# VectorE's mask moved behind the sums, outputs and evacuations of the same attention unit

**Profiler page.** How to read it: one execution, slowest core, us unless ns; L and a number is a source line. 1 busy time by engine, 2 the same in 40 slices (tenths; PEclk the granted TensorE clock), 3 DMA queues, 4 the chain that set the end, 5 groups by cost and what they waited for, 6 DMA issues and landing times.

```text
span 1927.8 us, 33278 instructions; the slowest of 8 cores (1911.0 to 1927.8 us)
## 1 busy us (share of the span) xinstructions
PE 1670.4 (87%) x11056; PEld 802.2 (42%) x11056; DVE 1238.5 (64%) x1971; ACT 809.6 (42%) x1067; POOL 593.7 (31%) x663
## 2 busy tenths in 40 slices
PE   3899988989898726999989989979989989989995
PEld 1344444545455502444444434334434434434442
DVE  0244445656566713894994994994994994995882
ACT  0355555656566712551451451441442442432440
POOL 1000000000001004453453453453462552553524
PEclk9899998989897956999999999999999999999997
DMA  9486945858672184431430531430531431431411
GB/s 142 82 153 128 141 149 139 183 135 190 153 165 89 51 229 93 175 132 38 181 131 23 197 113 42 175 132 33 186 109 55 178 118 53 159 116 45 153 66 44
DMA packets 99943, 235.04 MB, mean 122 GB/s; under 512 B 22336, under 2 KB 70592, under 8 KB 84288
## 3 DMA queue, kind: packets, MB, share of 16 engines
q1 hardware_dynamic: 62368, 186.78, 28.7%
q0 software_dynamic: 27488, 33.56, 12.9%
q10 hardware_dynamic: 9920, 12.59, 2.5%
HBM read 228.70 MB, written 49.28 MB: 144 GB/s over the span
## 4 chain that ended last, share of the span: by engine, by line
PE 52%; DVE 21%; issue 15%; ACT 4%; DMA 3%; POOL 1%; ACTq 1%; DVEq 1%; another core or an unknown queue 0%; SPq 0%; POOLq 0%
PE pall L618 16%; PE pall L604 12%; PE pall L545 6%; PE pall L482 5%; PE pall L514 4%; PE pall L494 4%; DVE sb_ys L878 4%; DVE sb_ys L868 3%; DVE sb_ys L865 3%; PE pall L584 3%; ACT sb_pt L671 3%; DVE sb_ys L875 2%; DVE sb_xr L840 2%; PE pall L477 2%; DMA sb_w_in_bf<-w_in 2%
## 5 line engine op out<-in xcount | busy, mean ns | idle before, releaser
L604 PE MATMUL pall<-sb_hT,sb_wu 128*128 128x512 bf16 x2816 | 643.2, 386 | 54.8 <-DVE sb_ys L878 53.4
L739 ACT ACTIVATE sb_ys<-pall,sb_cst 128x512 f32<-128x512 f32 x352 | 254.4, 773 | 476.6 <-PE pall L604 458.6
L604 PEld LDWEIGHTS pall<-sb_hT,sb_wu 128*128 128x128 bf16 x2816 | 276.3, 99 | 402.9 <-issue 94.0
L671 ACT ACTIVATE sb_pt<-pall 128x1024 bf16<-128x1024 f32 (+1 forms) x236 | 236.7, 1015 | 173.6 <-PE pall L514 157.2
L618 PE MATMUL pall<-sb_wd,sb_gT 128*128 128x512 bf16 x1408 | 305.2, 379 | 0.0
L956 POOL TENSOR_TENSOR sb_gT<-sb_ys 128x512 bf16<-128x512 f32 x176 | 192.0, 1091 | 221.8 <-ACT sb_ys L711 111.4
L979 POOL TENSOR_TENSOR sb_xr<-sb_xr,sb_gb 128x1024 f32<-128x1024 f32 x64 | 150.9, 2357 | 212.4 <-DVE sb_xr L855 212.4
L791 DVE TENSOR_TENSOR sb_pt<-sb_pt,sb_tabB 128x1024 bf16<-128x1024 bf16 (+1 forms) x172 | 121.6, 708 | 131.9 <-ACT sb_pt L671 131.6
L618 PEld LDWEIGHTS pall<-sb_wd,sb_gT 128*128 128x128 bf16 x1408 | 137.5, 98 | 164.4
L711 ACT ACTIVATE sb_ys<-sb_ys 128x512 f32<-128x512 f32 x176 | 110.7, 629 | 199.2 <-DVE sb_ys L875 198.8
L584 PE MATMUL pall<-sb_wo_bf,sb_at 128*128 128x512 bf16 x512 | 136.5, 415 | 49.3 <-DVE sb_xr L843 48.2
(11 more groups left out here) (73 smaller groups left out, 1611.6 us busy)
## 6 DMA issues: line engine op xcount, KB each, us to landing
sb_wu<-wup_d SPq DMA_DIRECT2D x88, 1024.0 KB, 4.9
sb_xb<-x_d SPq DMA_DIRECT2D x24, 1024.0 KB, 7.9
sb_xr<-x SPq DMA_DIRECT2D x32, 512.0 KB, 6.6
y<-sb_xr SPq DMA_DIRECT2D x32, 512.0 KB, 3.0
wup_d<-w_up POOLq DMA_DIRECT2D x11, 1024.0 KB, 21.3
sb_xb<-xT POOLq DMA_DIRECT2D x8, 1024.0 KB, 17.7
x_d<-sb_xb SPq DMA_DIRECT2D x8, 1024.0 KB, 7.2
accT_d<-sb_oT SPq DMA_DIRECT2D x64, 128.0 KB, 4.2
```

The costliest lines, as they stand in the source:

```text
L604: mm = pe.matmul(pall[:, pair_banks(u)[half], :], lhsT=wu[k % NWU][:, kc, off + half * 128:off + half * 128 + 128], rhs=hT[t % 2][:, kc, : ...
L671: act.activation(out=pt[i % NPT][:, :, lo:512], in_=pall[:, SLOT_BANK[("S", i)]:SLOT_BANK[("S", i)] + 2, lo:512], func=AF.Exp, scale=0.125 ...
L739: act.activation(out=ys[n % NY][:, half, 0:TT], in_=pall[:, pair_banks(PAIRS_T * t + i)[half], :], func=AF.Identity, scale=col(C_CW + cc * ...
```

**Starting point.**

| what | value |
|---|---|
| median of 3 runs | 1926.9 us |
| profiled execution | 1929.3 us, span of its slowest core 1927.8 us |
| TensorE busy | 1670.4 us (87%) |
| VectorE busy | 1238.5 us (64%) |
| ScalarE busy | 809.6 us (42%) |
| mask products on VectorE (L791), first 670 us | 234, 163.9 us busy, 220.0 us idle before them for the exponential |
| evacuations of Q (L780) | 48, mean 687 ns |
| copies (L801) and sums (L812) | 32 and 60, mean 1029 and 682 ns |
| normalised outputs (L824) | 62, mean 684 ns |

**Task.**

```python
proj = h @ w_in
qa, ka, va, qb, kb, vb = split(proj)
oa = rms_norm(mixer_a(qa, ka, va, sinks_a), norm_a_g)   # window of 128 keys, 8 heads
ob = rms_norm(mixer_b(qb, kb, vb), norm_b_g)            # dilated: (128,1), (512,4), (2048,16)
h = layer_norm(ALPHA * h + concat(oa, ob) @ w_o, ln1_g, ln1_b)
u = causal_dwconv(h @ w_up, conv_w, conv_b)
h = layer_norm(ALPHA * h + (gelu(u[gate]) * u[val]) @ w_down, ln2_g, ln2_b)
```

**Modification.** The step of a unit now leaves the mask out, and it is added where the step has ended: behind V of an earlier unit and behind the sums, evacuations and outputs that are due in this step. In mixer B it comes behind the Q projections that follow the step too. V and S keep their order; only VectorE has work of kind M, and so only its queue changes.

```diff
@@ attention_order, step(u)
         if u < len(UNITS):
             seq.append(("S", u))
-            seq.append(("M", u))
         while state["v"] <= min(u - lag, len(UNITS) - 1):
...
             if a_after[u] == n:
                 step(u)
+                seq.append(("M", u))
     first = sum(1 for n in a_after if n < NP)
     for u in range(first, len(UNITS) + 6):
         step(u)
         seq.extend(("Q", k) for k in range(NQ) if Q_AFTER[k] == u)
+        if u < len(UNITS):
+            seq.append(("M", u))
     return seq
```

**Forecast.** TensorE was taken to set the pace in the first 670 us, with about 37 us of its waits for VectorE to win. Gains of 9, 5, 3 and 2 us less 4 charged: 1926.9 - 19 + 4 = 1912 us, range 1897 to 1928.

**Outcome.** Run time went down by 1.4%.

The kernel after took 1903.4 us (median), against 1926.9 us before. The ratio is 0.9857, with a 95% interval of 0.9839 to 0.9874, so it became 1.3 to 1.6% faster. Ratios here compare undisturbed executions only; a median over all executions, as the 1903.4 us are (1900.8 over the undisturbed ones), can lie above them. The profiled executions last 1902.9 us after and 1927.8 us before on the slowest core. The slowest core hides a part: the mean span of the eight cores went from 1921.1 to 1889.7 us, by 31.4 us.

The account below looks back on a forecast made before the run.

Parts of the forecast that it names:

- 15 us net: Whole kernel: 19 us won less 4 us charged, from 1926.9 to 1912 us.
- the term of 9 us: Three turns between head pairs: TensorE's 5.39 us stop shrinks as the sum comes early, about 3 us each, 9 in all.
- The clock: Attention part: TensorE's clock falls less after shorter stops, some 2 us won.
- The steady tiles: Forecast's term for masks that now come straight behind their exponential: 3 us won.
- the count of what could be won: First 670 us: TensorE's waits for VectorE (masks 15.3, sums 14.7, outputs 8.1, evacuations 7.2 us), about 37 us without the start wait.
- Outputs and evacuations elsewhere: TensorE's waits for normalised outputs (8.1 us) and evacuations (7.2): about 5 us won, since other inputs come little earlier.
- The mask behind the projections: Behind each projection (1.90 us of TensorE), 48 masks come 1 to 3 us later, mostly within slack; 4 us charged.
- The strongest way to the other side: Slack too short behind 48 projections, TensorE waits about 0.7 us at each, turn gains pass into ScalarE waits; about 1945 us.
- two units of slack: Behind the projections: slack that mostly absorbs masks coming 1 to 3 us later.

**Why the prediction came out right, and where its sum was off.**

The forecast was 1912 us within 1897 to 1928, and 1903.4 us was measured. It had counted 15 us net; the medians show 23.5, the ratio 24 to 31. The mean span of the eight cores fell by 31.4 us, twice the forecast. Stages below are means over the cores, between the same two score products of TensorE, so that they hold the same work in every kernel.

**The main cause** is that a sum or an evacuation no longer stands in VectorE's queue behind a mask whose exponential isn't done. With masks moved behind sums and evacuations alone, in mixer B alone and still ahead of the projections' evacuations, the kernel took 0.9865 of the time before; the whole change took 0.9857. The turns to the next head pair, with the 12 units of stride 16 that follow, got 13.2 us shorter, and the tiles of the last pair 5.9.

**The turns: right in mechanism, the term of 9 us somewhat high.** The forecast gave 3 us for each of the three, because TensorE stood up to 5.4 us for a sum that waited behind a mask, and would meet the late exponential again. With just three masks moved, one at each turn, these stages went from 109.8 to 100.4 us and the kernel to 0.9951 of the time. Of these 9.4 us 6.1 are idle time of TensorE.

**The clock: right, and put too low.** The forecast gave 2 us because TensorE's clock would fall less after shorter stops. With the three masks moved, TensorE was busy 88.1 us at the turns instead of 91.4 with the same matmuls, and its clock stood at the lower level (granted 0.50, 1.2 GHz) for 32.6 us instead of 44.4. With the whole change it was 88.7 and 30.7 us. This is some 3 us. With only the logarithm moved the turns got longer, by 4.6 us, and so did the time at the lower level, to 53.9 us.

**The steady tiles: the term that was most mis-sized.** The forecast gave 3 us, "of masks that now come straight behind their exponential". The last pair's tiles alone gave 5.9. The three pairs with projections between their tiles gave 6.4 us with the mask kept ahead of those projections' evacuations (180.8 to 174.4, without the waits for x). The step that failed was the count of what could be won: it took only the time in which TensorE waits for VectorE. ScalarE also waited, 27.9 us in 26 waits, for a sum that its logarithm needs, and its next exponentials stood behind the logarithm. TensorE then waited under other names: in the last pair 5.4 us for masks and 4.8 for exponentials before, and 3.4 for masks after. With mask and sum in the old order and only the logarithm one unit later, the last tiles went from 48.2 to 42.8 us, of 42.3 with the whole change, which shows the cause there. In the tiles with projections the same edit gave only 1.3 us, where masks behind sums gave 4.0; what gives the rest is open. ScalarE had little to spare in the last pair: it was busy 63.7 of the 80.0 us from 570 to 650 us in the kernel after.

The Trainium skill, page "Perfetto Trace Analysis", section "Optimization Strategy", advises to look at the gaps of the engine one tunes for and ask which semaphore they wait for. This case agrees for the turns, and shows where to go on: from the mask that TensorE waited for to the exponential, and from there to the sum that ScalarE waited 27.9 us for.

**Outputs and evacuations elsewhere: right in kind, less than half of what came.** The forecast gave 5 us. Mixer A's long stage got 5.9 us shorter, where TensorE's waits for outputs fell from 8.1 to 1.8 us, and the units of stride 16 of the first pair of mixer B 2.6 us. The turns gained 3.8 us beyond the three masks. The change in mixer A alone gave all of the 5.9 us and 0.9968 of the time.

**The mask behind the projections: right.** It was charged with 4 us. With the mask kept ahead of the projections' evacuations, the kernel took 0.9824 of the time before instead of 0.9857, and the tiles of three pairs 174.4 us instead of 178.5, 4.1 us less. The strongest way to the other side, 0.7 us at each of 48 projections with the gains of the turns lost, did not come: two units of slack nearly cover the delay. Its sum was off too: 48 times 0.7 in place of the 4 us charged, and 9 us lost, make about 1951 us and not 1945.

**What the slowest core kept, and the luck in the total.** The terms were short by about half, and the measured time lies nearer to the forecast than they do because the time is that of the slowest core. Its span fell by 24.9 us and not by 31.4. On that core the tiles with projections took 60.9, 65.2 and 65.1 us, where a pair that nothing held up needed 59.4 to 59.7, and TensorE waited 8.2 us for reloaded x. Without these reloads every core had 59.4 to 59.8 us, which shows the cause of the long tiles. Their price is not settled: that kernel took 2 us less than the whole change by the times and 6 us less by the ratios.

**What to carry to other kernels.**

In an engine's queue, work whose inputs are ready belongs ahead of work that waits for a fresh result of another engine. In this kernel three such swaps were worth 9 us, but putting the mask behind a wait for TensorE, 48 times, cost 4. Count a late result on every engine that waits for it: the wait of ScalarE, which was not the busiest, held up the exponentials that TensorE needed. A few moved instructions at one place tell more about such a sum than the whole change does. And cut stages where the pacing engine does the same work in both kernels: cut at the instructions that were moved, 5 us of the turns' gain here looked like gain of the tiles.

**What the runs showed of the hardware that was not expected.**

The score products of the r16 units take 1.15 us for eight matmuls, those of stride 4 take 0.64 us, and it isn't the clock. Kernel after, TensorE's timeline and the windows around it (busy time, granted clock):

```profile
572.40 0.64 PE L516 MATMUL pall<-sb_bqk 64*128 64x128 bf16 x8
573.52 0.64 PE L516 MATMUL pall<-sb_bqk 64*128 64x128 bf16 x8
574.66 1.14 PE L516 MATMUL pall<-sb_bqk 64*128 64x128 bf16 x8
```

```profile
572.00:574.50 2.50, 2.50 (x44) 1.00 0.15 52
574.50:580.00 5.50, 5.50 (x68) 1.00 0.15 48
```

Both forms ran at a granted clock of 1.00; they differ in the stride of queries and keys in SBUF, 4 and 16 elements of bf16. At the lower level the r16 products take no longer: on this core 32 of them ran at 1.00 and 10 at 0.50, all in 1.14 to 1.16 us, the one at 583.38 us above among the latter. The Trainium skill, page "SBUF — State Buffer", section "Door 1: The DMA port swizzle", says that reads of bf16 can step over up to eight elements at full speed and pay beyond that. The trace agrees as far as it goes, 1.14 against 0.64 us; strides between 4 and 16 do not occur here, so the eight is not tested.
